# Where an expert's ranks sit in its 64 slots: consecutive ranks eight partitions apart

### What does this kernel compute?

```python
def _hier_moe(h, w_rg, b_rg, w_re, b_re, w_g, w_u, w_d):
    ...
    pg, gsel = lax.top_k(p_group, 1)            # one of 4 groups
    ...
    pv, pi = lax.top_k(pe, EXPERT_TOPK)         # 2 of its 8 experts
    wts = pg * pv / jnp.sum(pv, axis=-1, keepdims=True)
    ids = gsel * EXPERTS_PER_GROUP + pi
    combine = jnp.sum(jax.nn.one_hot(ids, N_EXPERTS, dtype=jnp.float32) * wts[..., None], axis=1)
    out = jnp.zeros((b * s, d), jnp.float32)
    for e in range(N_EXPERTS):
        he = jax.nn.silu(t @ w_g[e]) * (t @ w_u[e])     # 1024 -> 256
        out = out + combine[:, e:e + 1] * (he @ w_d[e]) # 256 -> 1024
    return out.reshape(b, s, d).astype(h.dtype)
```

### What does the change do?

The table `iota`, against which the ranks are compared, held s at slot s. It now holds s % 8 * 8 + s // 8: slot 0 takes rank 0, slot 1 rank 8, slot 2 rank 16, slot 8 rank 1, and so on. The ranks 0 to 7 sit in the slots 0, 8, ..., 56, the ranks 8 to 15 in the slots 1, 9, ..., 57. Nothing else changes: the table has the same shape, and every slot still has one rank.

```diff
-    c["iota"] = np.broadcast_to(np.arange(SLOTS), (P, SLOTS))
+    slot = np.arange(SLOTS)
+    c["iota"] = np.broadcast_to(slot % 8 * 8 + slot // 8, (P, SLOTS))
```

### What did one profiled run look like?

One profiled execution on the slowest core, in us unless ns is written; L12 is line 12 of the kernel. 1 busy time (PEld: TensorE's weight loads), 2 busy tenths in 40 slices (PEclk: granted clock), 3 DMA queues, 4 the chain that ended last, 5 costly groups with the idle time before them and its releaser, 6 DMA issues. The chain is left out here.

```text
span 2674.8 us, 33667 instructions
## 1 busy us (share of the span) xinstructions
PE 2517.3 (94%) x13581; PEld 1982.7 (74%) x13581; DVE 1477.4 (55%) x2202; ACT 997.3 (37%) x1412; POOL 330.9 (12%) x187
## 2 busy tenths in 40 slices
PE   8999999999999999999999999998999797979974
PEld 7777788888887778888887887777778565866542
DVE  4564456544646535545545765775864887455313
ACT  4246533322333555422222334334521587321112
POOL 0000004431500000135523000001000000001110
PEclk9999999999999999999999999999999899989997
DMA  4221133443322212424443234444343002369996
GB/s 152 82 72 55 63 113 124 143 143 119 110 88 82 64 56 71 142 95 142 143 141 94 79 93 134 135 134 144 122 152 110 17 2 80 97 246 394 424 425 242
DMA packets 265027, 355.99 MB, mean 133 GB/s; under 512 B 33444, under 2 KB 238756, under 8 KB 252196
## 3 DMA queue, kind: packets, MB, share of 16 engines
q1 hardware_dynamic: 256452, 333.30, 36.9%
q0 software_dynamic: 8320, 20.46, 2.1%
q10 hardware_dynamic: 96, 0.02, 0.0%
HBM read 337.38 MB, written 24.19 MB: 135 GB/s over the span
## 5 line engine op out<-in xcount | busy, mean ns | idle before, releaser
L210 PE MATMUL ps<-h_hi,w_hi 128*128 128x512 f32 (+1 forms) x1736 | 698.4, 402 | 22.0 <-DVE room L879 4.3
L212 PE MATMUL ps<-h_hi,w_lo 128*128 128x512 f32 (+1 forms) x1736 | 680.7, 392 | 0.0
L211 PE MATMUL ps<-h_lo,w_hi 128*128 128x512 f32 (+1 forms) x1736 | 680.4, 392 | 0.0
L187 ACT ACTIVATE w_hi<-w_raw 128x2048 fp32r<-128x2048 f32 (+1 forms) x168 | 316.8, 1886 | 742.8 <-PE ps L212 728.4
L192 DVE TENSOR_TENSOR w_lo<-w_raw,w_hi 128x2048 fp32r<-128x2048 f32 (+1 forms) x168 | 392.0, 2333 | 177.1 <-ACT w_hi L187 176.9
L210 PEld LDWEIGHTS ps<-h_hi,w_hi 128*128 128x128 f32 (+1 forms) x1736 | 328.7, 189 | 102.7 <-issue 35.6
L211 PEld LDWEIGHTS ps<-h_lo,w_hi 128*128 128x128 f32 (+1 forms) x1736 | 328.8, 189 | 70.0 <-issue 4.1
L212 PEld LDWEIGHTS ps<-h_hi,w_lo 128*128 128x128 f32 (+1 forms) x1736 | 328.0, 189 | 71.0
L210 PE MATMUL ps<-merged_hi,w_hi 128*128 128x512 f32 x640 | 249.8, 390 | 0.0
L212 PE MATMUL ps<-merged_hi,w_lo 128*128 128x512 f32 x640 | 249.1, 389 | 0.0
L211 PE MATMUL ps<-merged_lo,w_hi 128*128 128x512 f32 x640 | 249.0, 389 | 0.0
(11 more groups left out here) (488 smaller groups left out, 3538.6 us busy)
## 6 DMA issues: line engine op xcount, KB each, us to landing
w_raw<-in_w_in SPq DMA_DIRECT2D x268, 256.0 KB, 3.6
w_raw<-in_w_up SPq DMA_DIRECT2D x128, 256.0 KB, 3.5
w_raw<-in_w_down SPq DMA_DIRECT2D x128, 256.0 KB, 3.7
room<-in_w_ada SPq DMA_DIRECT2D x96, 256.0 KB, 6.0
expert_over_h<-in_w_exp_down SPq DMA_DIRECT2D x10, 1024.0 KB, 25.2
w_raw<-in_w_out SPq DMA_DIRECT2D x32, 256.0 KB, 3.5
ssd_e<-chunk_decays SPq DMA_DIRECT2D x32, 256.0 KB, 4.1
w_raw<-in_w_ssm_out SPq DMA_DIRECT2D x32, 256.0 KB, 3.6
```

The costliest lines, as they stand in the source:

```text
L187: act.activation(self.hi[:, q, :, 0:cols], raw[:, q, :, 0:cols], ACT.Copy).then_inc(self.hi_ready, 1)
L210: pe.matmul(out, w[0], x[0], start=start, stop=False)
L211: pe.matmul(out, w[0], x[1], start=False, stop=False)
L212: return pe.matmul(out, w[1], x[0], start=False, stop=stop)
```

### How fast was the old version?

| what | before |
|---|---|
| time, median of 3 runs | 2678.59 us |
| time of the profiled execution, its span | 2676.73 us, 2674.8 us |
| mean granted TensorE clock | 0.975 |
| TensorE (PE) busy | 2517.3 us, 94% |
| VectorE (DVE) busy | 1477.4 us, 55% |
| ScalarE (ACT) busy | 997.3 us, 37% |
| GpSimd (POOL) busy | 330.9 us, 12% |
| DMA of the software queue (gathers, scatters among it) | 20.46 MB, 2.1% of the engines' span |

### Did it help?

The kernel needs nearly the same time, 0.39% more.

The change made the kernel slower: 2691.61 us, median of 6 runs (2687.92 to 2694.85), against 2678.32 us for the kernel before (2676.52 to 2681.99). The medians lie 13.3 us apart; the ratio on record is lower, 1.0039 with a 95% interval of 1.0029 to 1.0048, or about 10.4 us, and the text goes by it. The profiled execution took 2691.3 us with a span of 2689.4 us. TensorE was busy 2524.6 us (before 2517.3), VectorE 1474.3 us (1477.4), and all engines have as many instructions as before (33667).

What follows compares the result with a forecast made beforehand. The prediction took the DMA engines to bound the expert stage. It counted 3.5 us from the staggered finish, half a microsecond from the last scatter and as much from the first gathers: 4.5 off 2678.6, giving 2674.0 us, range 2669.5 to 2679.5.

Steps and rivals of the forecast that it cites:

- eight neighbouring partitions: Expert stage: if each DMA engine serves eight neighbours, some engines carry most of the 8.40 MB of gathers and scatters before.
- The prediction's sentence on the slower side: Expert stage: engines take rows in turn, the new order creates imbalance, finish spreads about 5 us more, 2684 us; slower 0.10.
- an even load: Expert stage: cannot raise the rate of 422 to 425 GB/s with engines full until 2620; only removes the staggered finish.
- 5.3 us at most from the finish: End of expert stage: missing DMA share up to 2635 us, the most the last weights can come earlier; 3.5 us counted.
- the 4.5 us forecast: Whole kernel: total gain, 3.5 us from the finish plus half a microsecond each from last scatter and first gathers.

### Why was the prediction wrong?

The prediction was 2674.0 us, 4.5 us faster; the kernel took 2691.6 us and is 10.4 us slower by the ratio.

**The step that failed: which engine moves which partition.** The prediction let each DMA engine serve eight neighbouring partitions, said that no row showed it, and still left only 0.10 to a slower kernel. Under it, filling the front 32 of 64 slots loads half of the engines, and ranks in steps of eight repair that: with the experts' real token counts the heaviest engine falls from 128 rows to 73. The runs show the opposite. Placing ranks in steps of four made the kernel 5.1 us faster than before (ratio 0.9981), and exchanging two runs of sixteen ranks, with no spreading at all, made it 12.3 us slower (1.0046). Both fit engines that serve groups of four partitions, two groups 32 apart in each half tile. The Trainium skill, "DMA: Bandwidth & Descriptors", section "The descriptor swizzle", states this map for a transfer to 128 partitions. These runs agree with it for gathers and scatters that skip rows, as far as times of five placings can show. The prediction used the convention of eight partitions an engine from the Trainium skill, "DMA: Bandwidth & Descriptors", section Specifications, which gives a number and not which ones.

**The main cause.** Steps of eight put the first 32 ranks into the slots s with s % 8 below 4, that is into every other group of four. Under the map of fours, half of the engines get 860 of the 1,024 used rows on top of their equal share of the weights. The trace shows these two halves: it records 16 raises of a DMA's completion semaphore, read as one for each engine, and with the change the 32 of the last two weight loads come as 16 by 2631.9 us and 16 from 2643.9 to 2650.3 (eight engines early, eight late), where the kernel before had no gap over 1.8 us. The expert stage is bound by DMA, and a pair of experts needs its weights from all engines, so it waits for the slowest: TensorE's matmuls waited 31.2 us for weights, before 25.0. Counted from the first gather, the last weights landed after 248.0 us instead of 238.3, and the last scatter was issued 5.9 us behind them in all five kernels: this is the 9.7 us that the stage lost. The heaviest engine's rows, worked out from the experts' token counts (0.309 us a row: 8 KB at 26.5 GB/s), order all five kernels as the measured stage does:

| ranks placed | heaviest engine, rows (mean 64) | load against before | last weights, after the first gather | stage, first gather to last scatter | against before | timed against before |
|---|---|---|---|---|---|---|
| in steps of four | 73 | -4.9 us | 236.3 us | 242.1 us | -2.1 us | -5.1 us |
| in order (before) | 89 | 0 | 238.3 us | 244.2 us | 0 | 0 |
| in steps of eight (the change) | 113 | +7.4 us | 248.0 us | 253.9 us | +9.7 us | +10.4 us |
| in steps of eight in one half | 113 | +7.4 us | 247.7 us | 253.6 us | +9.4 us | +8.0 us |
| runs of sixteen exchanged | 124 | +10.8 us | 249.6 us | 255.5 us | +11.3 us | +12.3 us |

The load is (rows - 89) x 0.309 us, an estimate; the two columns behind it are from one profiled execution each, the last column is the ratio's distance from 1 times the median of the kernel before. The estimate has the order right and the sizes only roughly. Rows dealt in turn (p % 16) would have made steps of four slow (125 rows against 78) and left the exchanged runs as before (78): both came out the other way. Engines of eight neighbouring partitions, the prediction's reading, would have left the exchanged runs as before too (128 rows in both).

**The other side, sized too small.** The prediction's sentence on the slower side had the right consequence, that steps of eight create an imbalance, but from engines taking rows in turn, which the runs do not bear out; that it named a loss is luck. It priced it at 5 us, 2684 us, without a working, and gave it little chance. The finish after was much longer: at 2638 to 2644 us the DMA share was still 0.51, where before it had fallen to 0.21 by 2635. And the loss began earlier than the finish, at 399 GB/s between 2580 and 2620 us instead of 424.

**What held.** The stage is bound by DMA, nothing but the rows' places changed (8.40 MB on the software queue in both), and an even load is worth only a few microseconds, since the engines were full until 2620 us. The prediction allowed 5.3 us at most from the finish and counted 3.5; the even placing in steps of four brought the last weights 2.0 us earlier in the one execution that was profiled, and its timed gain is 5.1 us (2.7 to 7.5). What the timed gain has beyond the stage's 2.1 us is not located, so that 5.1 lies near the 4.5 us forecast may be luck. The change itself does not level the load.

**Ruled out, and open.** The gathers did not hold TensorE up: its matmuls waited 0.4 us for one before and not at all after, while the stage is 9.7 us longer. The granted clock fell to 0.91 between 2580 and 2620 us, where it was 1.00 before, but does not follow the loss: with the runs of sixteen exchanged it was 1.00 from 2460 to 2580 and 0.92 from 2580 to 2620, and that kernel lost most. The trace shows how many engines are late, but names no engine and no partition, so which partitions share an engine is inferred from five placings, not read.

### What carries over to other kernels?

Where a DMA skips part of its rows beside a stream that keeps all engines full, it matters which rows are skipped: the partitions decide which engines stay light, and here the stage ran at the pace of the heaviest one. Before spreading rows, find out which partitions share an engine, by two tables that differ in only that; here two orders that both look well spread, steps of four and steps of eight, lie on opposite sides of the plain order. A DMA share that falls slowly at the end of a stage, not at once, is the sign to look for; the area that it misses (5.3 us in the kernel before) was about what levelling gave here, 2.1 us in the stage and 5.1 us timed. How far apart the 16 raises of one DMA's completion semaphore lie tells it more directly: the kernel before spread those of its last two loads over 18.4 us, and the levelled one over 8.2.

### What did the runs show of the hardware that was not expected?

- A mean DMA share of 1.00 over 16 engines does not mean that placing is harmless: with the same 8.40 MB of gathered and scattered rows the stage took from 242.1 to 255.5 us, by the partitions alone.
- From 2460 to 2540 us, with the engines full, every kernel here moves 423 to 425 GB/s, and the levelled one (steps of four) holds 421 to 426 until 2632 us.
- A gather or scatter of 128 rows has 144 packets however many rows it uses (4608 for 32 of them); a used row's takes 0.159 us and a skipped row's, of 4 bytes, 0.009 us (medians from 2460 to 2560 us).
- Up to the first gather the five executions differ by 6.3 us (2397.38 to 2403.69), though four of the five kernels have the same instructions up to there: a profile of one execution each cannot be compared by its end alone, only by the stage.
